# Four of a block's eight modulation parts beside the attentions summed by VectorE during the projections

## The edit

Parts 0, 1, 2 and 6 are no longer multiplied on TensorE. VectorE multiplies each 128x1024 half slot by its column of `c` and adds it into one 128x1024 buffer, `ada_sum`: eight operations for a part. Four matmuls with a matrix of ones then sum that buffer over the partitions. VectorE's operations for parts 0 and 1 stand between the rotations of the diff projections, those of part 2 ahead of the diff attention, those of part 6 ahead of the NSA attention. TensorE's four matmuls follow job 6 (part 0) and job 10 (part 1), attention step 2 (part 2) and NSA step 1 (part 6); parts 3 and 4 move to steps 4 and 7. A slot that VectorE has summed is free by a semaphore of its own, `sum_used`. Elsewhere in the kernel, waits on `slot_used` are renumbered for the slots that no longer count there.

```diff
 SWAP_16 = [i ^ 8 if i < ROT_DIM else i for i in range(32)]
 SWAP_32 = [i ^ 16 for i in range(32)]
 ADA_FIRST = 2
-ADA_STEP = {"diff": (0, 1, 2, 3, 7), "nsa": (1, 5, 9)}
-ADA_X = {"diff": 0, "nsa": 6}
+ADA_DIFF, ADA_NSA = 5, 3
+ADA_AFTER = {6: 0, 10: 1}
+ADA_STEP = {"diff": (2, 4, 7), "nsa": (1, 5, 9)}
+SUM_X = (0, 1, 2, 6)
+ADA_X = {"diff": 2, "nsa": 6}
 ADA_ROUTER = {0: 5, 1: 9}
 
 
...
         def ada_slot(p, j):
             return ada_slots[p] + j
 
+        sum_slots = []
+        def sum_reserve():
+            sum_slots.extend(range(n_slot[0], n_slot[0] + 4))
+            ada_reserve()
+        def used(n):
+            return n + 1 - sum(s < n for s in sum_slots)
+        def await_free(sp, n):
+            if n in sum_slots:
+                sp.wait_ge(S("sum_used"), sum_slots.index(n) + 1)
+            else:
+                sp.wait_ge(S("slot_used"), used(n))
         def ada_view(n):
 
             return ring[:, n % RING, :].rearrange("p (k n) -> p k n", k=2)
...
             return [job(W[:, 256 * s:256 * s + 256], 8, 256, mm_T(src, 8, [(0, P, 0, 0), (P, P, 0, T)]),
                         s, need=need, eng="dve") for s in range(4)]
 
-        for _ in ADA_STEP["diff"]:
-            ada_reserve()
+        for x in range(ADA_DIFF):
+            (sum_reserve if x in SUM_X else ada_reserve)()
         ph["diff_out"] = len(jobs)
         out_jobs(A["diff_w_out"][0], "attention", qT)
         ada_reserve()
...
 
 
         D0 = st[:, :].rearrange("p (a n) -> p a n", a=TT)
+        ada_sum = extra[:, 0:1024]
         E1_HALVES = 6
         E1_DISPATCHES = 3
         LATE_ROUTER = {(0, 2): 2, (0, 4): 3}
...
                         if between and x == 0:
                             between()
                     last.then_inc(S(finished(j)[0]), 1)
+                    if j in ADA_AFTER:
+                        ada_summed(ADA_AFTER[j], 6)
 
             def rope(i):
                 buf, n, r0, rows, rot, _, _, need = ropes[i]
...
                     pe.wait_ge(S(users[user - 2][0]), users[user - 2][1])
                 return user % 2
 
+            def ada_summed(x, bank):
+                pe.wait_ge(S("sum_used"), 4 * SUM_X.index(x) + 4)
+                for j in range(4):
+                    last = mmul(ps[32 * j:32 * j + 32, bank, 0:T], K("ones")[:, 0:32], ada_sum[:, T * j:T * j + T],
+                                start=True, stop=True)
+                last.then_inc(S("ada_mm"), 1)
             def ada_other(x):
-                ada_part(ADA_FIRST + x, ps[:, o_bank(o_user["ada", x]), 0:T])
+                bank = o_bank(o_user["ada", x])
+                if x in SUM_X:
+                    ada_summed(x, bank)
+                else:
+                    ada_part(ADA_FIRST + x, ps[:, bank, 0:T])
 
             def ada_columns(xs, banks):
                 pe.wait_ge(S("ada_evac"), 1 + xs[-1] + 1)
...
                 act.wait_ge(S("act_chain"), chain[0])
 
             def ada_row(x, bank):
-                act.wait_ge(S("slot_used"), ada_slot(ADA_FIRST + x, 3) + 1)
+                if x in SUM_X:
+                    act.wait_ge(S("ada_mm"), SUM_X.index(x) + 1)
+                else:
+                    act.wait_ge(S("slot_used"), used(ada_slot(ADA_FIRST + x, 3)))
                 func(ada_rows[x], ps[:, bank, 0:T], ACT.Copy).then_inc(S("ada_evac"), 1)
 
             def evacuate(js):
...
                     if jobs[j]["eng"] == "act":
                         act.wait_ge(S(finished(j)[0]), finished(j)[1])
                         jobs[j]["evac"](jobs[j]["bank"]).then_inc(S("proj_evac"), 1)
+                    if j in ADA_AFTER:
+                        ada_row(ADA_AFTER[j], 6)
 
             def squares(n):
 
...
                 gain(n)
                 await_norm(dve, n)
 
+            def ada_sums(at, n):
+                for i in range(at, at + n):
+                    x, j = SUM_X[i // 4], i % 4
+                    slot = ada_slot(ADA_FIRST + x, j)
+                    dve.wait_ge(S(f"slot{slot % RING}"), 16 * (slot // RING + 1))
+                    if j == 0 and i:
+                        dve.wait_ge(S("ada_mm"), i // 4)
+                    for h in range(2):
+                        w, by = ada_view(slot)[:, h, :], cpad[:, 2 * j + h, 0:1]
+                        if j == 0 and h == 0:
+                            last = V.tensor_scalar(ada_sum, w, by, None, ALU.mult)
+                        else:
+                            last = V.scalar_tensor_tensor(ada_sum, w, by, ada_sum, ALU.mult, ALU.add)
+                        if h == 0:
+                            link(last)
+                    last.then_inc(S("sum_used"), 1)
+                    dve.wait_ge(S("sum_used"), i + 1)
             rope_at = [0]
 
             def ropes_until(end):
...
             dve.wait_ge(S("cos_ready"), 1)
 
             await_norm(dve, 0)
-            ropes_until(r_nsa)
+            for s in range(8):
+                ropes_until(s + 1)
+                if s >= 2:
+                    ada_sums(s - 2, 1)
+            ada_sums(6, 2)
 
             def begin(name):
                 neg_max(st_span[name][0])
...
                 normalise(st_span[name][0])
 
             begin("diff")
+            ada_sums(8, 4)
             attention("diff")
             dve.wait_ge(S("pn_std"), 1)
             V.reciprocal(pn[:, 0:16], pn[:, 0:16]).then_inc(S("pn_inv"), 1)
...
                                            colsA[:, 2, 16 * t:16 * t + 16].rearrange("p (j o) -> p j o", o=1)
                                            .to_broadcast([P, 16, NCMP]), ALU.add)
             last.then_inc(S("blk_ready"), 1)
+            ada_sums(12, 2)
             link(V.tensor_scalar(rt[:, 400:430], K("cmp_ok"), NEG, -NEG, ALU.mult, ALU.add))
             neg = rt[:, 400:430].rearrange("p (a o n) -> p a o n", a=TT, o=1)
             okb = K("cmp_ok").rearrange("p (a o n) -> p a o n", a=TT, o=1)
...
             for g in range(2):
                 last = V.tensor_tensor(vbd[:, g, :, :], vbd[:, g, :, :], bd, ALU.mult)
             last.then_inc(S("vbd_ready"), 1)
+            ada_sums(14, 2)
             dve.wait_ge(S("vt_ready"), 1)
             V.memset(misc[:, 58:59], 0.0).then_inc(S("att_go"), 1)
 
```

More of the change, by code:

```diff
@@ L446, in program @@
         nsa_w2 = len(jobs) - 2
-        for _ in ADA_STEP["nsa"]:
-            ada_reserve()
+        for x in range(6, 6 + ADA_NSA):
+            (sum_reserve if x in SUM_X else ada_reserve)()
         ph["nsa_out"] = len(jobs)
@@ L586, in finished @@
         def finished(j):
-            return ("slot_used", jobs[j]["slot"] + 1) if jobs[j]["last"] else ("job_part", part_no[j] + 1)
+            return ("slot_used", used(jobs[j]["slot"])) if jobs[j]["last"] else ("job_part", part_no[j] + 1)
         def evacuated(j):
@@ L847, in load @@
                 if n >= RING:
-                    sp.wait_ge(S("slot_used"), n - RING + 1)
+                    await_free(sp, n - RING)
                 sp.dma_start(dst, src).then_inc(S(f"slot{n % RING}"), 16)
@@ L965, in load_experts2 @@
                 expert_slots(1, range(0, 2))
-                sp.wait_ge(S("slot_used"), e2_slot[l, 0, 24] + 1)
+                sp.wait_ge(S("slot_used"), used(e2_slot[l, 0, 24]))
                 sp.dma_start(hT[:, 0:2, :], A["p_2"][l, 0].rearrange("(a p) n -> p a n", p=P)).then_inc(S("p_in"), 16)
@@ L1301, in attention @@
                 else:
+                    if name == "diff":
+                        pe.wait_ge(S("ada_evac"), 1 + len(ADA_AFTER))
                     await_need(pe, ("job", ph[{"diff": "diff_out", "mla": "even_out", "gqa": "odd_out"}[name]] - 1))
@@ L2044, in experts1 @@
                 for g in range(E1_GROUPS):
-                    act.wait_ge(S("slot_used"), n0 + 12 * g + 4)
+                    act.wait_ge(S("slot_used"), used(n0 + 12 * g + 3))
                     func(sg[:, 0:ff], ps[:, 0, 0:ff], ACT.Silu).then_inc(S("e1_sg"), 1)
@@ L2055, in experts1 @@
                         blocks(g + 1)
-                    act.wait_ge(S("slot_used"), n0 + 12 * g + 12)
+                    act.wait_ge(S("slot_used"), used(n0 + 12 * g + 11))
                     for h in range(2):
@@ L2082, in experts2 @@
                         evacuate(span[f"gate{l}"][:2])
-                    act.wait_ge(S("slot_used"), e2_slot[l, i, 31] + 1)
+                    act.wait_ge(S("slot_used"), used(e2_slot[l, i, 31]))
                     func(sg[:, :], psf(0, 2), ACT.Silu).then_inc(S("sg_ready"), 1)
@@ L2092, in experts2 @@
                             func(tail_rows[which], psf(4, 2), ACT.Copy).then_inc(S("tail_rows"), 1)
-                    act.wait_ge(S("slot_used"), e2_slot[l, i, 47] + 1)
+                    act.wait_ge(S("slot_used"), used(e2_slot[l, i, 47]))
                     for h in range(2):
@@ L2641, in experts1 @@
                     dve.wait_ge(S("e1_sg"), g0 + g + 1)
-                    dve.wait_ge(S("slot_used"), n0 + 12 * g + 8)
+                    dve.wait_ge(S("slot_used"), used(n0 + 12 * g + 7))
```

## The computation

```python
for i in range(DEPTH):                                 # DEPTH = 2
    mod = c_act @ ada_w[i] + ada_b[i]                  # ada_w[i]: 1024 x 6144
    sh1, sc1, g1, sh2, sc2, g2 = jnp.split(mod[:, None, :], 6, axis=-1)
    h = _rmsnorm(x, norm_g[i, 0]) * (1.0 + sc1) + sh1
    ...
    x = x + g1 * mix                                   # i = 0: diff attention of h, i = 1: NSA attention
    h = _rmsnorm(x, norm_g[i, 1]) * (1.0 + sc2) + sh2
    x = x + g2 * hier_moe(h, ...)                      # 32 routed experts of width 256
```

## Where the time went without the edit

| what | value |
|---|---|
| time, median of three runs | 2132.54 us |
| the profiled execution: time, span | 2130.7 us, 2128.6 us |
| TensorE (PE) busy | 1711.6 us, 80% of the span |
| VectorE (DVE) busy | 437.6 us, 21% |
| ScalarE (ACT) busy | 407.7 us, 19% |
| HBM traffic over the span | 389 GB/s |
| chain that ended last | PE 52%, DMA 36%, DVE 5% |
| granted TensorE clock, mean | 0.907 of full speed |

### Its profile

How to read it: one execution, slowest core, us unless ns; L and a number is a source line. 1 busy time by engine, 2 the same in 40 slices (tenths; PEclk the granted TensorE clock), 3 DMA queues, 4 the chain that set the end, 5 groups by cost and what they waited for, 6 DMA issues and landing times.

```text
span 2128.6 us, 31381 instructions
## 1 busy us (share of the span) xinstructions
PE 1711.6 (80%) x13201; PEld 1058.3 (50%) x13201; DVE 437.6 (21%) x1085; ACT 407.7 (19%) x961; POOL 0.6 (0%) x5
## 2 busy tenths in 40 slices
PE   6999997899999877999996575556899975765656
PEld 5868664567576544586762131211577541322213
DVE  3343210124633101135300010000253200100002
ACT  3041311123523111224121010000233210000001
POOL 0000000000000000000000000000000000000000
PEclk9999999999999999999998787887999998777878
DMA  9878799987636999934699999999926799999996
GB/s 358 273 271 333 291 415 418 370 246 259 215 139 279 391 405 417 318 127 139 227 409 419 421 421 421 421 422 421 364 90 259 281 418 421 421 421 421 421 422 272
DMA packets 186899, 716.14 MB, mean 336 GB/s; under 512 B 28636, under 2 KB 96136, under 8 KB 117896
## 3 DMA queue, kind: packets, MB, share of 16 engines
q1 hardware_dynamic: 186044, 713.61, 85.4%
q10 hardware_dynamic: 716, 0.53, 0.1%
HBM read 826.30 MB, written 1.05 MB: 389 GB/s over the span
## 4 chain that ended last, share of the span: by engine, by line
PE 52%; DMA 36%; DVE 5%; SPq 3%; ACT 2%; issue 2%; ACTq 0%; DVEq 0%
DMA ring<-in_w 27%; PE ps L1043 20%; PE ps L1518 7%; PE ps L1421 6%; DMA ring<-in_moe_w_up 6%; PE ps L1569 2%; PE ps L1020 2%; PE ps L1449 2%; PE ps L1431 2%; PE ps L1188 1%; PE ps L1404 1%; SPq L849 1%; DMA ring<-in_ada_w 1%; DMA ring<-in_moe_w_gate 1%; SPq L915 1%
## 5 line engine op out<-in xcount | busy, mean ns | idle before, releaser
L1518 PE MATMUL ps<-ring,ptb 128*32 128x512 f32 x1904 | 305.6, 796 | 192.7 <-DMA ring<-in_w 180.3
L1518 PEld LDWEIGHTS ps<-ring,ptb 128*32 128x32 f32 x1904 | 79.8, 140 | 404.8 <-issue 390.5
L1421 PE MATMUL ps<-ring,hT 128*32 128x256 f32 x3072 | 192.0, 408 | 50.8 <-DMA ring<-in_moe_w_up 29.2
L1569 PE MATMUL ps<-ring,pb 128*32 128x512 f32 x1024 | 149.2, 733 | 72.5 <-DMA ring<-in_w 71.2
L1421 PEld LDWEIGHTS ps<-ring,hT 128*32 128x32 f32 x3072 | 115.4, 117 | 133.7 <-issue 84.0
L1043 PE MATMUL ps<-xT,ring 128*128 128x256 f32 (+2 forms) x640 | 140.0, 388 | 1.4 <-ACT xT L1871 0.6
L1043 PEld LDWEIGHTS ps<-xT,ring 128*128 128x128 f32 (+2 forms) x640 | 115.0, 187 | 27.2 <-issue 9.0
L1569 PEld LDWEIGHTS ps<-ring,pb 128*32 128x32 f32 x1024 | 40.1, 130 | 173.0 <-issue 168.6
L1043 PE MATMUL ps<-hT,ring 128*128 128x256 f32 x544 | 121.1, 385 | 1.5 <-ACT hT L1871 1.5
L2705 DVE TENSOR_TENSOR kT<-pb,ps 128x1024 f32<-128x1024 f32 x8 | 9.8, 1221 | 512.0 <-ACT pb L2084 512.0
L1043 PEld LDWEIGHTS ps<-hT,ring 128*128 128x128 f32 x544 | 104.7, 194 | 17.0 <-issue 1.9
(11 more groups left out here) (507 smaller groups left out, 1878.0 us busy)
## 6 DMA issues: line engine op xcount, KB each, us to landing
ring<-in_w SPq DMA_DIRECT2D x358, 1024.0 KB
ring<-in_moe_w_gate SPq DMA_DIRECT2D x96, 1024.0 KB
ring<-in_moe_w_up SPq DMA_DIRECT2D x96, 1024.0 KB
ring<-in_moe_w_down SPq DMA_DIRECT2D x96, 1024.0 KB
ring<-in_ada_w SPq DMA_DIRECT2D x48, 1024.0 KB
ring<-in_diff_w_in SPq DMA_DIRECT2D x12, 1024.0 KB
ring<-in_w_o SPq DMA_DIRECT2D x8, 1024.0 KB
ring<-in_ple_gate_w SPq DMA_DIRECT2D x8, 1024.0 KB
```

The costliest lines, as they stand in the source:

```text
L1421: last = mmul(ps[32 * j:32 * j + 32, a, 0:ff], xblk[g % 2][:, k, 32 * j:32 * j + 32], w[j][:, ff * k:ff * k + ff], start=(k == 0), stop=(k ...
L1518: last = mmul(ps[32 * j:32 * j + 32, 2 * a + h, :], xg[:, k, 32 * j:32 * j + 32], w[j][2 * k2 + h], start=(k == 0), stop=(k == C - 1))
L1569: last = mmul(ps[32 * j:32 * j + 32, 6 + h, :], hidT2[:, c, 32 * j:32 * j + 32], w[j][2 * c2 + h], start=(c == 0), stop=(c == C - 1))
```

## Forecast, written ahead of the run

TensorE sets the pace around the diff attention, and the change makes its projections wait for VectorE. Waits of 23 us against perhaps 10 us saved there, and about nothing in the NSA attention, give +13 us: 2145 us, 2131 to 2157.

## Measured

The kernel now needs 1.0% more time.

The changed kernel takes 2150.12 us (median of four runs, 2143.97 to 2155.37), the kernel before 2128.76 us on the same chip (2117.11 to 2133.86): a ratio of 1.0103 with a 95% interval of 1.0078 to 1.0127. The forecast was 2145 us, 2131 to 2157.

A forecast was written before the change was run, and what follows sets the result against it.

The forecast's parts named there:

- The step that forecast the sign: Diff projections: TensorE, which set the pace without a gap, is made to wait for VectorE; slower given 0.60.
- Part 0's wait: After projection job 6: slots land at about 83 to 91 us, sums end near 101.5 us, TensorE stalls 17 us.
- Part 2's wait: Ahead of the diff attention: last slot freed by the last job, load 5 us later, 2.4 us sums; another 6 us.
- The attention's start: Diff attention: delayed by the stall after job 6 and the wait for part 2, together 23 us.
- The diff attention's own gain: Diff attention: loses three modulation parts from its steps, 11 us at most, perhaps 10.
- The NSA attention: One part goes, 3.66 us, but two slots' sums, 4.8 us, stand before its start: about nothing.
- The sum: Whole kernel: the waits against the parts saved in the attentions, +13 us.
- The time: Whole kernel: 2145 us, 2131 to 2157 us.
- The opposite outcome: Part 0's slots land before job 6 ends, nothing stalls, four parts saved give 2119 us; faster given 0.12.

## Looking back

### Why the prediction was right

The step that forecast the sign was that TensorE would stand behind VectorE's sums. It was right, and nearly in size. The main cause of the loss is that TensorE, which works in order, waits 17.3 us after its seventh projection job for VectorE's sums of part 0: with the four small matmuls that wait there, and the four of part 1, moved behind later projection jobs, and the same sums and loads, the kernel took 2128.56 us where the changed one took 2150.12, and that is the time of the kernel before (ratio 0.9996, 0.9979 to 1.0013).

- **Part 0's wait, forecast 17 us: measured 17.3 us.** It was split into late weights (first slot at 83 us; VectorE took it up at 83.94 us) and rotations between the sums. Its own terms, four slots of 2.4 us and three rotations of 2.8 us from 83 us on, end at 101.0 us and not at the 101.5 it wrote, a wait of 16.4 us; in the trace they took 18.5 us where these terms make 18.0, and began 0.9 us later. Both halves are shown: with the loads of part 0 moved ahead of the small loads the gap was 7.4 us, and with the rotations moved ahead of the sums and the loads left alone it was 9.3 us.
- **Part 2's wait, forecast 6 us: measured 5.9 us.** The attention's VectorE work began 7.9 us after the last projection instead of 2.0, since the last slot of part 2 is freed by that projection. With part 2 back on TensorE the 7.9 us were 2.0 again, and the kernel took 2144.99 us.
- **The attention's start, forecast 23 us later: measured 27.1 us** (150.94 against 123.85 us). The two waits make 23.2 us; the terms left out are the four matmuls of parts 0 and 1 (1.08 and 0.64 us) and the job behind the gap, which took 8.77 us instead of 7.17 at a lower clock. Together they are 3.3 us of the missing 3.9.
- **The diff attention's own gain, forecast 10 us: measured 9.0 us.** From its first VectorE work to the projection behind it 42.0 us became 33.1 us.
- **The NSA attention, forecast about nothing: 3.3 us slower in the traces** (161.6 against 158.3 us from the first load to the projection behind it). The forecast set two slots' sums, 4.8 us, against one part's matmuls, 3.66 us. The first was nearly right: the sums took 5.2 us, and the attention opened 4.15 us later (91.06 against 86.91 us after the first load). The second was too large: from there to the projection behind the attention the time fell only from 71.38 to 70.57 us, 0.8 us. Behind TensorE's 4.08 us wait the granted clock was 0.54 over 10 us, against 0.84 in the kernel before. With part 6 back on TensorE the stretch was 158.3 us again and the kernel took 2148.73 us; summed in one piece ahead of the mask, 157.0 us and 2146.13 us. Neither time is clear of the changed kernel's by its interval.
- **The sum, forecast 13 us: measured 21 us by the medians and 25 us in the traces.** Beside the terms above, 2.8 us came up between the diff attention and the NSA loads (the shift grew from 18.1 to 20.9 us). Of these, 1.7 us stand at ten matmuls in the routing, which took 4.01 us against 2.32; the granted clock over them was 0.57 against 1.00. They took 3.1 to 4.0 us in the traces of all the other kernels that sum parts on VectorE, too. Why the clock was lower there, and where the other 1.1 us come from, stays open: only one execution of the kernel before was profiled.
- **The time, forecast 2145 us: measured 2150.12 us.** It came closer than the change did. The forecast counted from 2132.54 us, and the kernel before took 2128.76 us as the median of four runs; those 3.8 us hide part of the 9 us by which the change was put too small. That part of the hit is luck.
- **The opposite outcome,** no wait, four parts saved and 2119 us (14.6 us less than 2132.5 is 2118), needed other loads than this change has: with the ring reordered so that the weights come early, the four sums took 2114.87 us, ratio 0.9926 (0.9902 to 0.9950), and in a second set of runs 2119.29 us, ratio 0.9944 (0.9925 to 0.9964).

The small loads hold SyncE's queue from 59.85 to 78.66 us, and from 67 us on 36 to 52 GB/s move, against 410 GB/s behind them. The Trainium skill, "DMA: Bandwidth & Descriptors", section "Rules for kernel authors", says to coalesce many small transfers into one large one, since under 64 KB they are mostly overhead. These loads have at most 64 KB, and the low rate agrees; no run here coalesced them.

### What to carry to other kernels

Work moved to an idle engine is free only if its data arrive while that engine is idle and if nobody asks for the result too early: check the landing of the operands in the order of loads, not the engine's idle share. The cheapest repair is to move the point at which the other engine waits; a change of three lines did that here, but only brought back the old time (2128.56 us). A gain came only where loads were moved as well: 2118.84 us with part 0 loaded ahead of the small loads, its sums put behind rotations that were ready, part 2 back on TensorE and part 6 summed in one piece, and 2114.87 us with the ring reordered so that slots freed early feed all four sums.

### What the runs showed of the hardware

A gap on TensorE costs more than its length. The windows view of the changed kernel gives, for each stretch, the busy time of the engines with their instructions, then the granted clock, the DMA share and GB/s:

```profile
85.00:102.00 17.00, 0.12 (x1) 0.00 (x0) 16.45 (x22) 0.60 (x1) 0.00 (x0) 0.64 0.81 325
102.00:104.00 2.00, 1.56 (x9) 0.70 (x10) 1.92 (x5) 0.38 (x1) 0.00 (x0) 0.50 0.00 0
104.00:108.00 4.00, 4.00 (x14) 3.27 (x13) 3.21 (x4) 0.00 (x0) 0.00 (x0) 0.66 0.00 0
108.00:112.00 4.00, 4.00 (x20) 3.54 (x19) 0.00 (x0) 0.00 (x0) 0.00 (x0) 1.00 0.00 0
```

In the gap the clock fell, stood at half speed (the 1.2 GHz level) for the first 2 us behind it, and was whole again after 108 us; in the kernel before it was 1.00 from 85 to 108 us. The four matmuls took 1.08 us instead of 0.64, and the job behind them 8.77 us instead of 7.17: 2.0 us in all. The ten matmuls in the routing show the price of the lower clock once more, in the kernel before and in the changed one; the rows of the 10 us ahead of them are the same in both traces, with waits of at most 0.5 us, and the cause is open:

```profile
211.32 2.32 PE L1109 MATMUL ps<-cst 128*128 128x256 f32 x10
229.46 4.01 PE L1132 MATMUL ps<-cst 128*128 128x256 f32 x10
```

A load issued 18.9 us earlier landed only 12.5 us earlier. With part 0 ahead of the small loads its first slot was taken up 11.6 us after its issue (59.81 to 71.42 us), while the transfers ran at 346 to 412 GB/s; at that rate some 4 MB move in the time (an estimate), where the slot has 1 MB, so other loads shared it. Behind the small loads, in the changed kernel, it took 5.3 us (78.66 to 83.94 us).
